# The odd layer's first gate stage in rounded matmuls, with the input split moved into it

### What does this kernel compute?

```python
def odd_mixer(h, w_in, w_out, sink, conv_w, a_log, dt_bias, onorm, rope=None, ctx=None):
    c_q, c_k, c_v, c_g, d_q, d_k, d_v, d_a, d_b, d_g = split_cols(h @ w_in, ODD_SIZES)
    ...
    y_c = o_c.reshape(B, T, C_W) * jax.nn.silu(c_g)
    qkv = short_conv(jnp.concatenate([d_q, d_k, d_v], axis=-1), conv_w)
    ...
    out = jnp.concatenate([y_c, y_d], axis=-1) @ w_out

y = y + gate * rms_norm(out, g_post[l])
```

### Which lines change?

In the odd layer the first gate stage takes its tokens in three groups of 384 and makes each product from three rounded matmuls per block: high x high, high x low, low x high. Its weights (`ga`, one block of 128 columns at a time) are split there, and so is the input; the projections' stage finds the input split. The decay work (`ab_*`) and the gate rows move by a product or so in the order, and the load of the gate's modulation weights is issued ahead of the decay work. Some small buffers move to make room.

```diff
+        w_ga = [rounded("w_ga0", GATE_AT + 4 * QW, KD * P)[:, :], rounded("w_ga1", Z_AT, KD * P)[:, :]]
...
+        def ga_parts(b):
+            i = chunk_no["ga1"]
+            o = (i % RING) * KD * SLOT
+            low = wring_r[:, o:o + KD * 512].rearrange("p (k n) -> p k n", n=512)[:, :, b * P:(b + 1) * P]
+            return wslot(i, 512)[:, :, b * P:(b + 1) * P], low, w_ga[b % 2].rearrange("p (k n) -> p k n", n=P)
...
         def gateA_pe(pe, l):
...
-                if l == 1 and n == 6:
+                if l == 1 and n == 7:
                     ab_sums_pe(pe)
-                if l == 1 and n == 8:
+                if l == 1 and n == 9:
                     ab_rows_pe(pe)
                 if n == 7:
                     gate_rows_pe(pe, l)
-                if n == 10:
+                if n == 10 + l:
                     gates_pe(pe, l)
                 if n >= 2:
                     pe.wait_ge(sm("gA_silu"), 12 * l + n - 1)
+                if l == 1:
+                    pe.wait_ge(sm("w_split"), SPLIT_AT["ga", b, 0])
+                    _, w_low, w_hi = ga_parts(b)
+                    z = ps[:, n % 2, 0:M]
+                    for k in range(KD):
+                        _, x_low, x_hi = x_parts(n % 3, k)
+                        if b == 0:
+                            pe.wait_ge(sm("w_split"), SPLIT_AT["x", n % 3, k])
+                        pe.matmul(z, w_hi[:, k, :], x_hi, start=(k == 0), stop=False)
+                        pe.matmul(z, w_hi[:, k, :], x_low, start=False, stop=False)
+                        mm = pe.matmul(z, w_low[:, k, :], x_hi, start=False, stop=(k == KD - 1))
+                    mm.then_inc(sm("gA_mm"), 1)
+                    continue
...
         def gateA_act(act, l):
+            mod_load(act, f"gateA{l}")
             if l == 1:
-                ab_act(act)
-            mod_load(act, f"gateA{l}")
+                split_high(act, "ga", 0, 0)
+                for k in range(KD):
+                    split_high(act, "x", 0, k)
+                for k in range(KD):
+                    split_high(act, "x", 1, k)
             for n in range(12):
...
+                if l == 1 and n == 0:
+                    for k in range(KD):
+                        split_high(act, "x", 2, k)
+                    split_high(act, "ga", 1, 0)
+                if l == 1 and n == 2:
+                    ab_act(act)
+                if l == 1 and n in (3, 6):
+                    split_high(act, "ga", n // 3 + 1, 0)
+                if l == 1 and n == 8:
+                    split_high(act, "w", 0, 0)
+                if l == 1 and n == 7:
+                    ab_sums_act(act)
                 if l == 1 and n == 9:
-                    split_high(act, "w", 0, 0)
-                if l == 1 and n == 6:
-                    ab_sums_act(act)
-                if l == 1 and n == 7:
                     ab_rows_act(act)
...
         def pre_act(act):
...
-            for k in range(KD):
-                split_high(act, "x", 0, k)
-            for k in range(KD):
-                split_high(act, "x", 1, k)
             act.wait_ge(sm("yA_stored"), 128)
             for h in range(4):
                 project(h, 0)
...
-                else:
+                project(h, 1)
+                if h == 0:
                     split_high(act, "w", 0, 1)
-                    for k in range(KD):
-                        split_high(act, "x", 2, k)
-                project(h, 1)
```

More of the change, by code:

```diff
@@ L242, in backbone @@
         MOD_ORDER = list(MOD_PART)
-        gpost_b = Region(9216).take(D)
-        gb2 = Region(9216 + D).take(D)
-        grow = Region(9216 + 2 * D).take(D)
+        gpost_b = gg[:, 1, :]
+        gb2 = [Region(9216 + D).take(D), con[:, CONST_AT["cos"][0]:CONST_AT["cos"][0] + D]]
+        grow = [Region(9216 + 2 * D).take(D), Region(WORK - 3240 + 2 * QW).take(D)]
         def mod_slots(stage):
@@ L358, in gates_sp @@
             sp.dma_start(gpost_b, g_post[l].partition_broadcast(P)).then_inc(sm("gate_in"), 16)
-            sp.dma_start(gb2[0:2, :], b_mod[l, 2 * D:].partition_broadcast(2)).then_inc(sm("gate_in"), 16)
+            sp.dma_start(gb2[l][0:2, :], b_mod[l, 2 * D:].partition_broadcast(2)).then_inc(sm("gate_in"), 16)
         def gate_rows_pe(pe, l):
@@ L370, in gates_pe @@
                     mm = pe.matmul(ps[:, 4 + 2 * cnd + j, :], cst("sel", cnd, P)[0:2, :],
-                                   grow[0:2, j * 512:(j + 1) * 512], start=True, stop=True)
+                                   grow[l][0:2, j * 512:(j + 1) * 512], start=True, stop=True)
             mm.then_inc(sm("gate_ps"), 1)
@@ L377, in gate_rows_dve @@
             for q in range(4):
-                v.tensor_copy(grow[0:2, 256 * q:256 * q + 256], mod_quarter(2, q))
+                v.tensor_copy(grow[l][0:2, 256 * q:256 * q + 256], mod_quarter(2, q))
             v.drain()
-            v.tensor_tensor(grow[0:2, :], grow[0:2, :], gb2[0:2, :], ALU.add).then_inc(sm("gate_rows"), 1)
+            v.tensor_tensor(grow[l][0:2, :], grow[l][0:2, :], gb2[l][0:2, :], ALU.add).then_inc(sm("gate_rows"), 1)
         def gates_dve(v, l):
@@ L1087, in gateA_act @@
         def gateA_act(act, l):
+            mod_load(act, f"gateA{l}")
             if l == 1:
-                ab_act(act)
-            mod_load(act, f"gateA{l}")
+                split_high(act, "ga", 0, 0)
[3 more added lines that the diff above has]
+                    split_high(act, "x", 1, k)
             for n in range(12):
-                m = TOKENS[n % 3][1]
+                m = TOKENS[n % 3][1] if l == 0 else M
                 act.wait_ge(sm("gA_mm"), 12 * l + n + 1)
@@ L1106, in gateA_dve @@
             if l == 1:
-                ab_dve(v)
+                split_low(v, "ga", 0, 0)
+                for k in range(KD):
+                    split_low(v, "x", 0, k)
+                for k in range(KD):
+                    split_low(v, "x", 1, k)
             for n in range(12):
-                b, (o, m) = n // 3, TOKENS[n % 3]
+                b, (o, m) = n // 3, (TOKENS[n % 3] if l == 0 else (M * (n % 3), M))
                 v.wait_ge(sm("gA_silu"), 12 * l + n + 1)
@@ L1112, in gateA_dve @@
                 v.tensor_tensor(y, g_sl[n % 2][:, 0:m], y, ALU.mult).then_inc(sm("gA_done"), 1)
-                if l == 1 and n == 10:
+                if l == 1 and n == 0:
+                    for k in range(KD):
+                        split_low(v, "x", 2, k)
+                    split_low(v, "ga", 1, 0)
+                if l == 1 and n == 2:
+                    ab_dve(v)
+                if l == 1 and n in (3, 6):
+                    split_low(v, "ga", n // 3 + 1, 0)
+                if l == 1 and n == 8:
                     split_low(v, "w", 0, 0)
@@ L1116, in gateA_dve @@
                     gate_rows_dve(v, l)
-                if l == 1 and n == 8:
+                if l == 1 and n == 9:
                     ab_sums_dve(v)
-                if n == 9:
+                if n == 9 + l:
                     gates_dve(v, l)
@@ L1806, in backbone @@
         assert early.at <= NT * QW
-        er3 = Region(er_.at)
+        er3 = Region(MOD_AT["gateA1"] + KD * 512)
         c_z = er3.take(NT * 16)
@@ L1812, in backbone @@
         c_t = er3.take(NT * 8)
-        c_gcT = con[:, CONST_AT["cos"][0]:CONST_AT["cos"][0] + P]
+        c_gcT = er3.take(P)
+        assert er3.at <= GATE_AT
         def tiles_of(ap):
@@ L2045, in gates_load @@
             sp.dma_start(d_gate, gB_dram[:, h * P:(h + 1) * P].rearrange("(t p) n -> p t n", p=P)).then_inc(sm("gate_in"), 16)
-        SPLITS = [("w", 0, 0)] + [("x", p, k) for p in range(2) for k in range(KD)] + [("w", 0, 1)] + [("x", 2, k) for k in range(KD)]
-        SPLITS += [("w", 0, 2), ("w", 1, 0)]
+        SPLITS = [("ga", 0, 0)] + [("x", p, k) for p in range(3) for k in range(KD)] + [("ga", b, 0) for b in range(1, 4)]
+        SPLITS += [("w", 0, b) for b in range(3)] + [("w", 1, 0)]
         for h in range(1, 4):
@@ L2073, in gb_parts @@
             return wslot(i, 512)[:, k, :], wring_r[:, o:o + 512], gb_high[k]
+        def ga_parts(b):
[3 more added lines that the diff above has]
+            return wslot(i, 512)[:, :, b * P:(b + 1) * P], low, w_ga[b % 2].rearrange("p (k n) -> p k n", n=P)
         def split_parts(what, a, b):
-            return w_parts(a, b) if what == "w" else x_parts(a, b) if what == "x" else gb_parts(a)
+            return w_parts(a, b) if what == "w" else ga_parts(a) if what == "ga" else x_parts(a, b) if what == "x" else gb_parts(a)
         def split_high(act, what, a, b):
@@ L2085, in split_high @@
                     act.wait_ge(sm("zp_ps"), 9 * a - 6 + 3 * b)
+            elif what == "ga":
+                weights(act, "ga1")
+                if a >= 2:
+                    act.wait_ge(sm("gA_mm"), 12 + 3 * (a - 1))
             elif what == "gb":
                 weights(act, "gb1")
-                if a < 4:
-                    act.wait_ge(sm("c_gcT_stored"), 16)
-                else:
+                if a >= 4:
```

(6 more changed lines are left out.)

### Where does the old version spend its time?

One profiled execution on the slowest core, in us unless ns is written; L12 is line 12 of the kernel. 1 busy time (PEld: TensorE's weight loads), 2 busy tenths in 40 slices (PEclk: granted clock), 3 DMA queues, 4 the chain that ended last, 5 costly groups with the idle time before them and its releaser, 6 DMA issues.

```text
span 1949.3 us, 31594 instructions
## 1 busy us (share of the span) xinstructions
PE 1725.6 (89%) x13068; PEld 1168.6 (60%) x13068; DVE 899.0 (46%) x1653; ACT 738.3 (38%) x1558; POOL 328.3 (17%) x325
## 2 busy tenths in 40 slices
PE   3996999889899999899997899998999879888898
PEld 1663444335455554477565565468887768887686
DVE  1577555301122226533465553146667355775532
ACT  2461444440122222422353455145556344454421
POOL 0000567670000000000000344000000043222000
PEclk9996899989899999899998899999999999999899
DMA  9102000012200020744302000312222331224032
GB/s 337 45 1 89 1 1 1 1 36 91 73 1 1 1 90 27 265 151 151 112 22 79 1 1 1 122 59 69 82 92 89 126 102 57 82 77 134 4 124 95
DMA packets 68604, 140.98 MB, mean 72 GB/s; under 512 B 6165, under 2 KB 32089, under 8 KB 68334
## 3 DMA queue, kind: packets, MB, share of 16 engines
q1 hardware_dynamic: 47342, 80.05, 11.9%
q0 software_dynamic: 8640, 33.75, 5.0%
q10 hardware_dynamic: 12480, 25.17, 3.6%
HBM read 107.71 MB, written 31.17 MB: 71 GB/s over the span
## 4 chain that ended last, share of the span: by engine, by line
PE 67%; DVE 8%; ACT 7%; issue 6%; DMA 4%; POOL 2%; DVEq 1%; POOLq 1%; ACTq 1%; PEld 1%; SPq 0%; PEldq 0%
PE ps L1082 7%; PE ps L558 7%; PE ps L1416 3%; PE ps L569 3%; PE ps L1442 3%; PE ps L1248 3%; PE ps L1249 3%; PE ps L1250 3%; PE ps L942 3%; PE ps L904 3%; PE ps L927 2%; DVE work L973 2%; POOL work L878 2%; PE ps L928 2%; DMA work<-in_w_mod 2%
## 5 line engine op out<-in xcount | busy, mean ns | idle before, releaser
L878 POOL TENSOR_TENSOR work<-gg,work 128x512 f32<-128x512 f32 (+3 forms) x208 | 227.5, 1114 | 209.5 <-ACT gg L1041 169.6
L973 DVE TENSOR_REDUCE work<-ps 128x1 f32<-128x512 f32 (+2 forms) x272 | 145.1, 562 | 121.0 <-PE ps L904 119.1
L1041 ACT ACTIVATE gg<-ps 128x512 f32<-128x512 f32 (+3 forms) x256 | 128.7, 517 | 145.4 <-PE ps L928 84.7
L1082 PE MATMUL ps<-hT,wring 128*128 128x512 f32 (+1 forms) x384 | 132.4, 506 | 4.3 <-DVEq L186 4.3
L558 PE MATMUL ps<-wring,hT 128*128 128x512 f32 x288 | 130.8, 608 | 3.3 <-ACT hT L431 3.3
L904 PE MATMUL ps<-kA,qA 128*128 128x128 f32 (+3 forms) x336 | 114.8, 379 | 16.9 <-DVE window_r L961 5.8
L942 PE MATMUL ps<-gg,work 128*64 128x512 f32 (+3 forms) x512 | 120.0, 548 | 0.9 <-ACT gg L1041 0.9
L1248 PE MATMUL ps<-hT_r,f_yh 128*128 128x512 f32 x288 | 117.2, 407 | 3.9 <-DVE wring_r L1313 3.9
L927 PE MATMUL ps<-qA,kA 128*128 128x512 f32 (+3 forms) x256 | 108.7, 425 | 13.2 <-ACT gg L1041 10.1
L1250 PE MATMUL ps<-hT_r,f_yl 128*128 128x512 f32 x288 | 114.6, 398 | 0.0
L1082 PEld LDWEIGHTS ps<-hT,wring 128*128 128x128 f32 x384 | 65.0, 197 | 71.8 <-issue 64.8
(11 more groups left out here) (410 smaller groups left out, 3660.4 us busy)
## 6 DMA issues: line engine op xcount, KB each, us to landing
work<-in_w_mod ACTq DMA_DIRECT2D x10, 2048.0 KB, 11.8
work<-in_x_sample SPq DMA_DIRECT2D x16, 512.0 KB, 5.4
wring<-in_w_in_even POOLq DMA_DIRECT2D x4, 2048.0 KB, 9.2
out_y_sample<-work SPq DMA_DIRECT2D x16, 512.0 KB, 3.1
work<-out_y_sample SPq DMA_DIRECT2D x16, 512.0 KB, 4.8
wring<-in_w_in_odd POOLq DMA_DIRECT2D x3, 2048.0 KB, 9.1
wring<-in_w_in_odd POOLq DMA_DIRECT2D x12, 512.0 KB, 6.7
yA_gated<-work SPq DMA_DIRECT2D x8, 576.0 KB, 2.8
```

Of the source, the lines that this page charges most:

```text
L878: mm = pool.tensor_tensor(to, pT[2 * (i % 2) + j][:, 0:(qb - qa) * P], to, ALU.add)
L973: v.tensor_reduce(dst, src, AX.X, ALU.max).then_inc(sm("mx_used"), 1)
L1041: act.activation(pT[2 * (i % 2) + j][:, 0:n], ps[:, ST_BANKS[j], 0:n], ACT.Exp, scale=0.125).then_inc(sm("p_done"), 1)
L1082: mm = pe.matmul(ps[:, n % 2, 0:m], w[:, k, b * P:(b + 1) * P], hT[:, k, o:o + m], start=(k == 0), stop=(k == KD - 1))
```

### How fast was the old version?

| | before |
|---|---|
| time, median of 3 | 1960.05 us (1959.34 to 1963.66) |
| profiled execution | 1951.28 us, span 1949.3 us |
| TensorE matmul busy | 1725.6 us, 89% |
| VectorE busy | 899.0 us, 46% |
| ScalarE busy | 738.3 us, 38% |
| mean granted TensorE clock | 0.955 |
| chain that ended last, TensorE | 67% |
| chain that ended last, VectorE and ScalarE | 8% and 7% |

### What happened to the run time?

Faster: a run takes 0.91% less time than it did.

| | before | after |
|---|---|---|
| time, median of 4 | 1959.69 us (1959.30 to 1963.66) | 1941.81 us (1941.17 to 1945.82) |
| profiled execution | 1951.28 us, span 1949.3 | 1941.72 us, span 1939.9 |

The ratio is 0.9909, 95% interval [0.9892, 0.9926]: 17.9 us faster, where 10 were forecast and 1945 was the low end of the range. The two profiled executions differ by only 9.4 us of span, about what was forecast. So two questions stand: what the change did in its own stages, and why the timed runs say nearly twice as much as the traces.

The account below looks back on a forecast made before the run. TensorE was taken to set the gate stage's time. About 6 us net there, 3 ahead of the projections and 1.3 to 2 behind made about 10.5, less 0.5 for table reloads: 1950 us, range 1945 to 1957.

Parts of the forecast that it names:

- Products 13.8 us shorter: Gate stage of the odd layer: 12 products of 24 rounded matmuls, 4.2 us each, need 50.4 us instead of 64.2.
- First matmul 4 us late: Gate stage start: first matmul waits for DMA issue (1.0 us), two weight splits (about 1.1) and one input split.
- Pacing by VectorE's splits: Gate stage: first three products wait for input splits, 1.3 us; third and fourth products' further waits, another 2 to 3.
- The 4 us ahead of the projections shrink by 3: From weight split to the projections' first matmul: 4 us falls under 1, since that split ends earlier.
- What follows loses 1.3 to 2 us of split pacing: Projections' stage: first three products and what follows them no longer wait for input splits, 1.3 to 2 us gained.
- The end follows: Kernel's end: it follows the chain of the changed stages, so the total gain is about 10.5 us.
- 0.5 us for table reloads between shorter products: ScalarE's table reloads between the shorter products: 0.5 us taken off the gain.
- The strongest counter case: Early gate products: TensorE at lower clock for four or five, 3.5 us each, ScalarE holds two banks; ends near 1963 us.

### Why the gain came out near its size and the time fell outside the range

The main cause of the gain: the twelve gate products as three rounded matmuls per block instead of one fp32 matmul. With those products alone put back to fp32, and the moved split left as it was, the kernel took 1956.88 us, 0.9994 of the kernel before with an interval from 0.9977 to 1.0011, while the changed kernel beside it took 1945.85, 0.9929. The moved split is about even: with the DMA issue that now runs ahead of it, it delays the gate stage by 4.1 us, and the projections' stage gives back 2.4 at its start and 3.2 in its course.

Term by term, the prediction's sum (10 us of gain) against the traces:

- Products 13.8 us shorter: 11.9. From the stage's first matmul to its last SiLU it took 61.4 us, against 73.3 before (1224.76 to 1298.05). A rounded product of 384 tokens at full clock takes 4.18 us (two took 8.37); the forecast said 4.2. But the first product ran mostly at the lower clock and took 6.24 us (1230.48 to 1236.72), 2.1 more. The sum counted this in the kernel before (8.83 us for 6.92) and put it at nothing in the new one.
- First matmul 4 us late, behind DMA issue, weight split and first input split: 4.1 (4.2 from the attention's end at 1226.26 to 1230.48, against 0.1 before).
- Pacing by VectorE's splits, that is products waiting for split inputs, 1.3 and 2.6 us lost: nothing. TensorE was busy for all 61.37 us from the first matmul to the end of the last product. The 1.3 had been read from the projections' first three products, 13.9 us where 12.6 were reckoned; TensorE never waited there either (14.10 of 14.10 us busy), and its matmuls were longer, 0.32 us at the lower clock.
- The 4 us ahead of the projections shrink by 3: by 2.4, from 3.6 us between the last SiLU and the first matmul to 1.2, as ScalarE's table load went out of the path together with the split. Doing the split again in its old place brought 2.6 us of it back.
- What follows loses 1.3 to 2 us of split pacing: 3.2 us to the last gate tile, but by the clock. Before, TensorE was idle for 3.6 us ahead of the projections, and its granted clock over their first ten microseconds was 0.86, 0.86 and 0.70 in three traces; now it is idle for 1.2, and the clock was 1.00 in all three. The same 1224 matmuls up to the solve took 235.6 us of TensorE time before and 232.6 now.
- The end follows: not wholly. Some 1.9 us came back in the recurrence's solve and 0.5 in the last stage, in three traces against three. In the changed kernel with the products put back to fp32 the solve was as long (284.1 us in its one trace, 281.0 to 281.6 in the kernel before, 283.0 to 283.3 in the changed one), so the rounded products aren't the cause. Nor is the granted clock alone: the kernel before took 281.6 us there at 0.96 and 281.0 at 0.94. The cause stays open.
- 0.5 us for table reloads between shorter products: none. TensorE was busy for 61.4 of the stage's 66.8 us, and its 5.4 idle are those ahead of the first matmul (4.2) and ahead of the projections (1.2).

The sum of the stages is 10.9 us against a forecast of 10. That closeness is partly luck: 3.9 us of pacing that never came stand against 1.9 too much for the products and 2.4 lost at the end. The strongest counter case, the lower clock held over several products while the splits pace them, didn't happen: after a dozen matmuls at about 0.32 us the rest ran at 0.175. Three matmuls at the lower clock, 0.96 us, last longer than one split, 0.55, so TensorE didn't wait for the splits there.

What failed for the time is the step from the sum to it: 1960.05 less 10, plus 7 and less 5. It took the median of three timed runs as the kernel's level and left no room for the spread of executions. In 60 further executions the kernel before ran from 1951.04 to 1967.30 us with a median of 1957.0, and the page itself showed an execution of 1951.28, 8.8 us under the time that it stood beside; a fall of 10 from that one execution would have put the low end near 1941. A level of 1957.0 less the 10.9 of the stages gives 1946.1, inside the range; the changed kernel's eleven later executions have a median of 1945.48, and all fifteen run from 1937.62 to 1949.28. So the four of the first set, 1941.81, lay low by the draw, and those of the kernel before beside them, 1959.69, lay high: 17.9 us in that set, 13.9 and 14.3 in the two later ones (ratios 0.9929 and 0.9927). The spread isn't in the changed stages. Two traces of the kernel before that differ by 5.6 us in span show the stretch from the end of the attention to the first projection matmul at 77.6 us in both, and the time of an execution follows its mean granted clock (correlation -0.87).

What stays open: ratios of 0.993 are worth about 14 us and the stages account for 10.9. The 3 us between lie within the interval of each ratio, about 5 us either way. Taken together, the later executions of the two kernels differ by 14.1 us in their means and by 11.5 in their medians, so whether 3 us are missing at all wasn't settled, nor whether the kernel before loses them in executions that no trace shows.

### What carries over to other kernels?

An fp32 product that TensorE bounds is worth replacing by three rounded ones where the splits can be shared with the next stage: here 5.16 us became 4.18 per 384-token product, and moving the split ahead was even only because a later stage no longer paid for it. Before a longer stretch of matmuls is put down to a wait, look at whether TensorE is idle in it and how long each matmul is: here 14.10 us of 14.10 were busy, and the 1.3 us too many were matmuls of 0.32 us for 0.175. Where a change moves an idle stretch of TensorE, ask what the clock does behind the old place and the new. Before a range is given, compare the profiled execution's own time with the timed runs: a gap between them as large as the effect means that the level itself is uncertain by that much. Judge a small change by the same stage in several traces, bounded by the same instructions; the gate stage was constant to 0.1 us where the total moved by 6.

### What did the hardware show that was not expected?

One kernel on one core, with nothing else changed, took 1951.04 to 1967.30 us. The difference goes with TensorE's granted clock, 0.943 to 0.957 as a mean of the execution. Two traces that differ by 5.6 us show lower clocks in two places: over the first 440 us it was 0.93 in one and 0.91 in the other, in the solve 0.96 and 0.94. Only the part ahead of the change was longer, though, by 6.0 us; the solve was 0.6 us shorter at the lower clock. The Trainium skill, "TensorE: Matmul & The Clock Gate", section "What's actually happening", says that the number of matmuls at the lower clock varies between runs of the same kernel and puts the penalty of that ramp under 1% of a typical span. The traces agree that it varies; here the clock fell again all through the kernel (0.93, 0.97 and 0.94 over the three stretches ahead of the change), and the spread alone, 16 us, is 0.8% of the span.

A short idle stretch of TensorE cost time beyond its own length. In four traces (the kernel before three times, and the changed kernel with the split done again) 3.6 to 3.8 us without a matmul ahead of the projections were followed by matmuls of 0.32 us, at a granted clock of 0.70 to 0.86 over the next ten microseconds. In the four others 1.2 us were followed by matmuls of 0.17 to 0.18, at 1.00.
